# A decoder step on eight cores: prompt and sample attention as two programs, or as one

### What is the reference?

```
def mla_attend(q_lat, q_rope, c_kv, k_rope, q_pos, k_pos):
    s = (jnp.einsum('bqhl,bkl->bhqk', q_lat, c_kv)
         + jnp.einsum('bqhr,bkr->bhqk', q_rope, k_rope)).astype(jnp.float32) * SM_SCALE
    mask = k_pos[None, :] <= q_pos[:, None]
    s = jnp.where(mask[None, None], s, -jnp.inf)
    p = jax.nn.softmax(s, axis=-1).astype(c_kv.dtype)
    return jnp.einsum('bhqk,bkl->bqhl', p, c_kv)
...
            past_c = cache_kv_latent[j, page_table].reshape(Bs, past_len, KV_LORA).astype(c_s.dtype)
            past_r = cache_k_rope[j, page_table].reshape(Bs, past_len, QK_ROPE).astype(r_s.dtype)
            c_all = jnp.concatenate([past_c, c_s], axis=1)
            r_all = jnp.concatenate([past_r, r_s], axis=1)
            os_ = mla_output(mla_attend(ql_s, qr_s, c_all, r_all, pos_s, k_pos_s), w_uv[j], w_o_mla[j])
```

### What does the change do?

The attention stage and the sample stage become one program, in which the orders of TensorE, ScalarE and VectorE alternate between prompt tiles and sample pairs. All turned tiles, of prompt and sample, go through one ring of two PSUM banks in one fixed order (before: two banks for the prompt's probabilities, with the turned outputs in the sums' own banks, and four for the sample). The prompt's sum has one bank where it had two. The cached rows of the sample are summed into four column groups of 32 rows in place of one, and a matmul with a stacked identity adds the groups. The gather of the cache is issued in the query stage, on GpSimd ahead of the query products there; VectorE computes the row numbers before the later key norms. The masks are loaded in the query stage; the output weights are loaded at the start of the joint program.

```diff
+            for dst, name in ((k.causal, "causal"), (k.front, "front"), (k.new_mask, "new_mask"), (k.own_query, "own_query"), (k.row_spread, "row_spread")):
+                sp.dma_start(dst[:], t[name]).then_inc(k.masks_landed, 16)
...
-            for norm in key_norms:
-                norm.scale(dve, 0)
+            key_norms[0].scale(dve, 0)
             dve.wait_ge(index_landed, 32)
             for n, per_page in enumerate((2 * RUNS_PER_PAGE, 2 * RUNS_PER_PAGE, RUNS_PER_PAGE)):
-                dve.tensor_scalar(k.run_ids[:, n:n + 1], pages[:], float(per_page), offset[:, n:n + 1], ALU.mult, ALU.add)
+                dve.tensor_scalar(k.run_ids[:, n:n + 1], pages[:], float(per_page), offset[:, n:n + 1], ALU.mult, ALU.add).then_inc(runs_set, 1)
+            for norm in key_norms[1:]:
...
+            pool.wait_ge(runs_set, 3)
+            pool.wait_ge(k.w_uq_landed, 16)
+            for n, (dst, src) in enumerate(((k.cache[0], half_runs(t)), (k.cache[1], half_runs(t)),
+                                            (k.cache_rope, t["cache_k_rope"].rearrange("l n (r s) d -> (l n r) (s d)", s=RUN)))):
+                pool.indirect_dma_start(dst[:], None, src, bass.IndirectOffsetOnAxis(ap=k.run_ids[:, n:n + 1], axis=0)
+                                        ).then_inc(k.cache_landed[n], 16)
...
-def sample_stage(nc, c, own, t, k):
...
+    RING = 2
...
+        scores_bank = ps("scores", [P, 4 * 512])
+        ring = [ps(f"turn_bank{j}", [P, 512]) for j in range(RING)]
+        attended, work = ps("attended", [P, 512]), ps("s_work", [P, 512])
+        s_score = [scores_bank[:, (2 + j) * HALF:(3 + j) * HALF] for j in range(2)]
+        s_out, spread_max, s_sum = work[:, 0:KV_LORA], work[:, KV_LORA:KV_LORA + P], work[:, KV_LORA + P:KV_LORA + P + 1]
...
+        USES = (keys_uses(0) + probs_uses(0) + keys_uses(1) + probs_uses(1) + out_use(0) + keys_uses(2) + probs_uses(2) + out_use(1)
+                + keys_uses(3) + probs_uses(3) + out_use(2) + probs_uses(4) + out_use(3) + probs_uses(5) + out_use(4) + probs_uses(6) + out_use(5)
+                + [(("s_probs", 0), "act"), (("s_probs", 1), "dve"), (("new",), "dve")] + probs_uses(7) + out_use(6) + out_use(7) + [(("s_out",), "dve")])
...
+            def attend(g):
+                pe.wait_ge(*kept_by(place(("probs", g, len(turns(g)) - 1))))
+                if g:
+                    pe.wait_ge(out_set, g)
+                for kt in range(g + 1):
+                    mm = pe.matmul(attended[:, 0:KV_LORA], probT[g % 2][:, kt, :], k.rows[:, kt, :], start=(kt == 0), stop=(kt == g))
+                mm.then_inc(summed, 1)
...
+            def attend_sample(a):
+                pe.wait_ge(*kept_by(place(("s_probs", a))))
+                for x in range(PER * a, PER * (a + 1)):
+                    for g in range(PER):
+                        row = 16 * a + 8 * (g // 2) + 2 * (x % PER) + g % 2
+                        pe.matmul(s_out[g * ROWS:(g + 1) * ROWS, :], s_probT[:, x, g * ROWS:(g + 1) * ROWS], latent_row(row),
+                                  start=(x == 0), stop=(x == 2 * PER - 1 and g > 0))
...
+            scores(0)
+            scores(1)
             pe.wait_ge(k.cache_landed[2], 16)
             pe.wait_ge(k.cache_landed[0], 16)
             turn_keys(0)
+            turn_probs(0)
+            scores(2)
+            attend(0)
             turn_keys(1)
+            turn_probs(1)
+            scores(3)
+            attend(1)
+            turn_out(0)
             score_pair(0)
             pe.wait_ge(k.cache_landed[1], 16)
             turn_keys(2)
+            turn_probs(2)
+            attend(2)
+            turn_out(1)
             score_pair(1)
             turn_keys(3)
+            turn_probs(3)
...
-            for x in range(2 * PER):
-                for g in range(PER):
-                    row = 16 * (x // PER) + 8 * (g // 2) + 2 * (x % PER) + g % 2
-                    pe.matmul(out_bank[:], probT[:, x, g * ROWS:(g + 1) * ROWS], latent_row(row), start=(x + g == 0), stop=False)
-            pe.matmul(out_bank[:], new_probT[0:SAMPLE, :], k.new_rows[:], start=False, stop=True)
-            pe.matmul(total, own_query[:, 1, :], row_total[:], start=True, stop=True).then_inc(batch_done, 1)
...
+            turn_out(2)
+            turn_probs(4)
+            scores(5)
+            attend(4)
+            scores(6)
+            turn_out(3)
+            turn_probs(5)
+            attend(5)
+            scores(7)
+            turn_out(4)
+            spread_row_max()
+            turn_probs(6)
+            attend(6)
+            turn_out(5)
+            turn_sample_probs()
+            turn_probs(7)
+            attend_sample(0)
+            turn_out(6)
+            attend(7)
+            attend_sample(1)
+            pe.wait_ge(*kept_by(place(("new",))))
+            pe.matmul(s_out[0:ROWS, :], new_probT[0:SAMPLE, :], k.new_rows[:], start=False, stop=True)
+            pe.matmul(s_sum, row_spread[:], s_total[:], start=True, stop=True).then_inc(batch_done, 1)
+            turn_out(7)
+            wait_free(pe, ("s_out",))
+            pe.wait_ge(s_out_set, 1)
             for l in range(LC):
-                mm = pe.matmul(bank_of(("out",))[:, l * ROWS:(l + 1) * ROWS], out_rows[:, l * P:(l + 1) * P], c.ident[0:ROWS, 0:ROWS],
+                mm = pe.matmul(bank_of(("s_out",))[:, l * ROWS:(l + 1) * ROWS], s_out_rows[:, l * P:(l + 1) * P], own_query[:, 1, :],
...
+            exponential(0)
+            exponential(1)
+            keep_keys(act, "act", act.copy, 0)
+            keep_probs(0)
+            exponential(2)
+            keep_keys(act, "act", act.copy, 1)
+            keep_probs(1)
...
+            bound(0)
+            bound(1)
+            keep_keys(dve, "dve", dve.tensor_copy, 0)
+            bound(2)
+            set_out(0)
+            keep_keys(dve, "dve", dve.tensor_copy, 1)
+            bound(3)
+            set_out(1)
```

More of the change, by code:

```diff
@@ L1769, in attention_stage @@
 def attention_stage(nc, c, own, t, k):
+    PER = 4
+    PAIRS = RUN // (2 * PER)
+    ROWS = HEADS * DEC_SEQ
+    HALF = PER * P
+    KEYS = 2 * HALF
+    SMALL = QT // 2
+    RING = 2
     with ExitStack() as ctx:
@@ L1779, in attention_stage @@
         top, bias, total, inv = (sb(n, [P, QT]) for n in ("row_max", "row_bias", "row_total", "row_inverse"))
[L1780 to L1783, removed]
@@ L1784, in attention_stage @@
-        inverted, out_set, out_turned, out_kept = sem("inverted"), sem("attended_set"), sem("attended_turned"), sem("attended_kept")
-        block = ctx.enter_context(nc.Block())
-        turns = [(g, list(range(a, min(a + 4, g + 1)))) for g in range(QT) for a in range(0, g + 1, 4)]
-        of_tile = [[n for n, (x, _) in enumerate(turns) if x == g] for g in range(QT)]
+        latent, rope = k.cache, k.cache_rope
+        rope_both = sb("q_rope_both", [P, 2, HEADS, SAMPLE])
+        s_max, s_bias, s_total = sb("s_row_max", [P, 1]), sb("s_bias", [P, 1]), sb("s_row_total", [P, 1])
@@ new lines, in attention_stage @@
+        diagonal, query_max, own_max = sb("s_max_diagonal", [P, P]), sb("s_query_max", [P, ROWS]), sb("s_own_max", [P, ROWS])
+        s_inv, s_out_rows = sb("s_inverse", [P, 1]), sb("s_out_rows", [P, KV_LORA])
+        s_scores = sb("s_scores", [P, KEYS + SAMPLE])
+        new_probT = sb("s_new_prob_turned", [P, ROWS])
+        keysT = [{x: sb(f"s_keys{j}_{n}", [P, HALF]) for n, x in enumerate(((0, 0), (0, 1), (1, 0), (1, 1), "rope"))} for j in range(2)]
+        s_probT = sb("s_prob_turned", [P, 2 * PER, P])
@@ new lines, in attention_stage @@
+        exp_done, summed = sem("exp_done"), sem("attended")
+        turned, kept = sem("turned"), {"act": sem("turned_kept_act"), "dve": sem("turned_kept_dve")}
+        inverted, out_set = sem("inverted"), sem("attended_set")
+        crossed, zeroed, q_half_set, new_empty = sem("q_rope_crossed"), sem("s_zeroed"), sem("q_rope_half_set"), sem("s_new_empty")
+        s_scored, score_kept = sem("s_scored"), sem("s_score_kept")
+        maxed, diagonal_set, max_spread, query_maxed, own_set, s_biased = (sem(f"s_{n}") for n in (
+            "row_maxed", "diagonal_set", "max_spread", "query_maxed", "own_max_set", "biased"))
@@ new lines, in attention_stage, with score, turns, probs_uses @@
+        s_exp_done, batch_done, s_inverted, s_out_set = sem("s_exp_done"), sem("s_batch_done"), sem("s_inverted"), sem("s_out_set")
+        block = ctx.enter_context(nc.Block())
+        def score(g):
+            at = g % 2 * (512 if g < SMALL else 2 * 512)
+            return scores_bank[:, at:at + (g + 1) * P]
+        def turns(g):
+            return [list(range(a, min(a + 4, g + 1))) for a in range(0, g + 1, 4)]
+        def probs_uses(g):
+            return [(("probs", g, j), "act") for j in range(len(turns(g)))]
@@ new lines, in keys_uses, with out_use @@
+        def keys_uses(m):
+            return [(("keys", m, (0, 0)), "act"), (("keys", m, (0, 1)), "dve"), (("keys", m, (1, 0)), "act"),
```

(203 more changed lines are left out.)

90 lines of the change are left out of this document (16 added, 74 removed).

### What did one profiled run look like?

How to read it: one execution, slowest core, us unless ns; L and a number is a source line. 1 busy time by engine, 2 the same in 40 slices (tenths; PEclk the granted TensorE clock), 3 DMA queues, 4 the chain that set the end, 5 groups by cost and what they waited for, 6 DMA issues and landing times. The chain is left out here.

```text
span 1524.0 us, 21375 instructions; the slowest of 8 cores (1502.2 to 1524.0 us)
## 1 busy us (share of the span) xinstructions
PE 1443.0 (95%) x9018; PEld 1379.9 (91%) x9018; DVE 643.2 (42%) x965; ACT 377.3 (25%) x599; POOL 403.2 (26%) x218
## 2 busy tenths in 40 slices
PE   7899999999889999999999999999998888888998
PEld 6899998899789999999999999999997775548998
DVE  6797977308644132231313223231427554213112
ACT  6244315233440202112020211112023232311001
POOL 0489843413230303121131302122043310000000
PEclk9899988789999999999999999999999999999999
DMA  6102210510210202020120202011120048009780
GB/s 200 43 28 32 77 49 1 159 63 1 70 43 28 71 27 70 22 62 29 56 64 21 83 15 70 28 56 43 42 69 15 0 151 283 3 12 320 272 308 16
DMA packets 80549, 114.31 MB, mean 75 GB/s; under 512 B 9092, under 2 KB 67208, under 8 KB 75464
## 3 DMA queue, kind: packets, MB, share of 16 engines
q1 hardware_dynamic: 80024, 107.71, 23.5%
q0 software_dynamic: 432, 5.24, 1.1%
HBM read 110.95 MB, written 1.99 MB: 74 GB/s over the span
## 5 line engine op out<-in xcount | busy, mean ns | idle before, releaser
L324 POOL TENSOR_TENSOR w_lo<-w_raw,w_hi 128x1024 fp32r<-128x1024 f32 x80 | 195.2, 2442 | 606.9 <-ACT w_hi L319 606.9
L63 PE MATMUL gate_bank<-operand_hi,w_hi 128*128 128x344 f32 (+1 forms) x560 | 180.9, 323 | 13.7 <-DVE summed L1558 4.2
L64 PE MATMUL gate_bank<-operand_lo,w_hi 128*128 128x344 f32 (+1 forms) x560 | 180.8, 323 | 0.0
L65 PE MATMUL gate_bank<-operand_hi,w_lo 128*128 128x344 f32 (+1 forms) x560 | 180.4, 322 | 0.0
L63 PE MATMUL up_bank<-operand_hi,w_hi 128*128 128x344 f32 (+1 forms) x536 | 171.6, 320 | 2.3 <-DVE operand_lo L251 2.3
L64 PE MATMUL up_bank<-operand_lo,w_hi 128*128 128x344 f32 (+1 forms) x536 | 171.3, 320 | 0.0
L65 PE MATMUL up_bank<-operand_hi,w_lo 128*128 128x344 f32 (+1 forms) x536 | 170.9, 319 | 0.0
L1498 DVE TENSOR_TENSOR summed<-summed,down_bank 128x344 f32<-128x344 f32 (+1 forms) x224 | 114.4, 511 | 96.3 <-PE down_bank L65 96.3
L63 PE MATMUL proj<-operand_hi,w_hi 128*128 128x344 f32 (+1 forms) x432 | 145.1, 336 | 5.1 <-POOL w_lo L324 2.6
L64 PE MATMUL proj<-operand_lo,w_hi 128*128 128x344 f32 (+1 forms) x432 | 143.8, 333 | 0.0
L65 PE MATMUL proj<-operand_hi,w_lo 128*128 128x344 f32 (+1 forms) x432 | 143.6, 332 | 0.0
(11 more groups left out here) (346 smaller groups left out, 2978.1 us busy)
## 6 DMA issues: line engine op xcount, KB each, us to landing
w_raw<-in_conv_blocks SPq DMA_DIRECT2D x27, 512.0 KB, 6.0
w_raw<-in_w_ffn_gate SPq DMA_DIRECT2D x22, 512.0 KB, 5.0
w_raw<-in_w_ffn_up SPq DMA_DIRECT2D x22, 512.0 KB, 4.8
w_raw<-in_w_ffn_down SPq DMA_DIRECT2D x22, 512.0 KB, 3.5
w_gate<-in_own_gate_tiled SPq DMA_DIRECT2D x11, 1024.0 KB, 6.9
w_up<-in_own_up_tiled SPq DMA_DIRECT2D x11, 1024.0 KB, 9.4
w_down<-in_own_down_tiled SPq DMA_DIRECT2D x11, 1024.0 KB, 11.5
summed<-in_w_o_tiled SPq DMA_DIRECT2D x1, 4096.0 KB, 31.3
```

Of the source, the lines that this page charges most:

```text
L63: pe.matmul(out, w_hi(k), x_hi(k), start=(k == 0), stop=False)
L64: pe.matmul(out, w_hi(k), x_lo(k), start=False, stop=False)
L65: mm = pe.matmul(out, w_lo(k), x_hi(k), start=False, stop=(k == chunks - 1))
L324: pool.tensor_tensor(self.c.w_lo[s][:], self.c.raw[r][:], self.c.w_hi[s][:].bitcast(F32), ALU.subtract).then_inc(self.lo_set, 1)
```

### How fast was the old version?

| | us |
|---|---|
| median of 3 runs | 1517.44 |
| lowest and highest run | 1514.67, 1538.67 |
| profiled execution, span of the slowest core (core 2) | 1524.0 |
| spans of the eight cores | 1502.2 to 1524.0 |
| TensorE busy, whole span | 1443.0 (95%) |
| VectorE, ScalarE, GpSimd busy | 643.2, 377.3, 403.2 |

### What was expected?

TensorE, together with the waits of two serial chains, was taken to bound the kernel where the change acts. 9 + 10 + 4 - 4 - 3 - 4 gives 12 us, the tail some 3 more: 15 us gained, 1502 us, range 1487 to 1513.

### What happened to the run time?

New time over old: 0.9915, so faster.

The kernel after the change took 1503.76 us (median of 4 runs, 1501.54 to 1505.41); the kernel before 1517.91 us (4 runs). The medians differ by 14 us; the ratio is 0.9915, 95% interval [0.9895, 0.9935]. The profiled execution has a span of 1503.6 us on core 3.

A forecast was written before the change was run, and what follows sets the result against it.

The forecast's parts named there:

- a shorter sample sum: Sample sum, 64 narrow matmuls of 15.3 us: column groups overlapping two to four deep leave 4 to 7 us, gain about 9.
- filled idle time: Prompt and sample attention: most of TensorE's 16 us idle is filled by the other attention's matmuls, gain about 10 us.
- regained clock: Attention, granted clock 0.94 and 0.90 before: some of the clock is regained, gain about 4 us.
- a shorter tail: Added to the summed gain of 12 us: the shorter tail gives some 3 us more.
- an early gather: Gather beside the query stage's loads: attention about 4 us later, then TensorE waits for it about 3 us.
- the waits for only two banks of turned tiles: Two turn banks instead of four: TensorE outruns its copies, an estimated 0.2 us on each of 20 key turns, 4 us.
- a later key: Query stage: GpSimd issues the gather before the products that the key needs, so attention is reached about 4 us later.
- two small tiles: Start of attention: TensorE runs two small tiles, then waits about 3 us for the gather, landing near 1272 us.

### Why was the prediction right?

I forecast 1502 us in a range of 1487 to 1513, 15 us less than before; 1503.76 us were measured, 14 less. The forecast added up a shorter sample sum (9 us), filled idle time (10), regained clock (4) and a shorter tail (3), less an early gather (4 + 3) and the waits for only two banks of turned tiles (4). The direction and the size came out. Not every term did: the sum and the idle time gave more than I had, the clock and the tail almost nothing, and the cost of the gather lay elsewhere than I said. That these misses cancel to 2 us is in part luck.

**The main cause of the gain is the four column groups.** The sample sum writes its products into four groups of 32 PSUM partitions in turn, where it wrote one. Put alone into the kernel before, they took the time to a ratio of 0.992 [0.9891, 0.9948]; the whole change has 0.9915. Taken back alone from the kernel after, they cost 10.3 us of attention. The sample sum fell from 15.31 us to 3.86. I had forecast 4 to 7 us, and 9 us of gain; the overlap is close to four deep, and the gain was 10 to 11. The Trainium skill, page "TensorE: Matmul & The Clock Gate", Part 3 (packing small matmuls), says that narrow matmuls whose outputs start at different multiples of 32 PSUM partitions run at the same time, three of them with 2.38 times the speed. The traces agree and, with four, go further: 14.18 us for 64 records in one group (the kernel after with the sum put back) and 3.86 us in four, both at full clock, is 3.7 times.

**The idle time fell nearly as forecast; the clock's gain hardly showed.** In the attention TensorE's idle time fell from 15.8 to 7.4 us on the profiled cores, by 8.4; I had 10, less 4 for the two banks, whose waits are idle time too. The granted clock of the second half rose from 0.90 to 1.00; the first half stayed at 0.94. But the busy time fell only from 89.6 to 79.0 us, 10.6 us, and the sample sum alone accounts for 11.4. Outside the sum TensorE was busy for 74.3 us before and 75.1 after. Of the 4 us that I had for the clock about 1 can be seen, inside the sum: in one group it took 15.31 us at a granted clock of 0.91 and 14.18 at full clock. What took up the rest is not shown.

**The step that failed is where the early gather costs its time.** I had 4 us in the query stage, through slower loads and a later key, and 3 us more in the attention, where TensorE would wait for the gather after two small tiles. In fact the query stage's own work was not later: VectorE's last product there came 24.8 us after the first rope product before and 25.0 after (medians of eight cores). And TensorE waits for the gather nowhere in the attention. The wait lies ahead of it: the query stage does not end before the last part of the gather has landed. TensorE's idle time at that change of stage rose from 3.2 to 10.8 us on the profiled cores, and the query stage from 25.1 to 32.0 us (medians of eight cores). In four kernels with the gather issued there (the change, the change with two stores of SyncE moved, the change with the sum in one group, and the kernel before with the early gather alone), on all 32 core records, the first prompt score starts 0.41 to 0.50 us after the landing. With the gather put back behind the stage, the stage took 24.3 us; with the gather alone added to the kernel before, it took 32.8. SyncE's long last issue in the stage, a store of new rows held for 5.70 us, has no part in it: with the two stores of new rows moved into the attention the stage still took 31.5 us and the ratio was 0.9912. I had the landing about right: near 1272 us, which is 33.5 us after the first rope product of that profile, and it came 31.5 us after it. So 4 + 3 us agree with the 6.9 measured by luck: the later key did not come, and in its place the two small tiles, which I had running ahead of the landing, had to stay behind it.

**The two banks.** Waits for turned keys to be copied are 3.0 us in six places, 4 forecast. My 0.2 us on each of 20 turns came from no row, and no run changed the banks alone, so that it is the two banks that cost these 3 us is not shown.

**What the other parts of the change are worth.** With the sample sum in one group and the gather early in both, the two stages took 103.0 us of attention and the interleaved program 96.6: the interleaving gains 6.4 us. The early gather that it needs costs 7.7 us in the query stage (25.1 to 32.8, alone in the kernel before) and gives back 2.9 in the attention (105.9 to 103.0). The two nearly cancel: that is why the change as a whole (0.9915) stands where column groups alone (0.992) do. Without the early gather the interleaved program is slower than the two stages, 108.0 us against 95.4 with the same column groups, because TensorE then waits 22.2 us for a gather that the separate prompt stage had hidden. The difference of 0.0005 between the two ratios is well inside their intervals, and without the column groups interleaving and early gather together have 0.9985 [0.997, 0.9999]; so whether they gain anything in the end stays open, with these 2 us of 1518 as the best sign of a gain.

The rest of the balance, medians over the cores: query +6.9, attention -19.6, last stage +0.9 (156.1 to 157.0), and the query stage begins 1.6 us sooner, which the change does not explain. The 3 us forecast for a shorter tail are not there: from the end of the sample sum to the next stage it is 2.7 us before and 2.9 after, and the last stage is no shorter.

### What carries over to other kernels?

When a change has several parts, price the one that removes work by itself first: here a few lines of column groups carried the time, and the large rewrite around them about broke even. A transfer started a stage earlier helps only if nothing at the end of that stage waits for it; compare issue plus landing with the first instruction of the next stage on every core, because the wait is charged to the change of stage and names no transfer. Before two stages are interleaved, ask what the first had been hiding for the second.

### What was not expected of the hardware?

- In a stage in which GpSimd issued indirect transfers, the end came with their landing, although no instruction of that stage reads the data: the next stage's first matmul starts 0.41 to 0.50 us after it (32 core records of four kernels). That GpSimd's leaving of its program is what waits is an inference from which engine issued them; the records name no holder. A transfer of SyncE did not hold the stage: a 1 MB load that SyncE issued there landed 1.8 us after the next stage's first matmul on one core of the change's profile, and after it on 14 of the 24 core records of the three interleaved kernels with the early gather.
- The same 64 narrow matmuls took 6.51 us in one place and 2 x 1.93 us in another. In the kernel before with column groups they stand behind waits of 2.6, 2.1 and 0.8 us, the stretch ahead of them had a granted clock of 0.50 (1.2 GHz), and so had their first 3.2 us. Inside the joint program, where TensorE had been busy, it was 1.00 (2.4 GHz).
